# Two feed-forward layers on one core: high and low token halves in one 512-column matmul per weight block

### Which function is being tuned?

```python
def sq_relu_mlp(h, up_w, down_w):
    return jnp.square(jax.nn.relu(h @ up_w)) @ down_w
...
def swiglu(h, w_gate, w_up, w_down):
    return (jax.nn.silu(h @ w_gate) * (h @ w_up)) @ w_down
...
h = h + sq_relu_mlp(rmsnorm(h, norm_mlp_w), mlp_up_w, mlp_down_w)
...
x = x + swiglu(rms_norm(x, norm_ffn_g[l]), w_gate_ffn[l], w_up_ffn[l], w_down_ffn[l])
```

### What does the change do?

High and low tokens lie side by side in one tile `xs`. Per weight block, one matmul with the high weight streams both (512 columns, a whole PSUM bank: high product in the first half, rest in the second), and a second with the low weight and the high tokens adds into the second half. The halves are added afterwards: ACT copies the second half out of PSUM, and DVE adds the first half to it. In the squared-ReLU layer DVE then does ReLU and square in one instruction, ACT copies its result to `ff_h`, and the weight splits of that iteration come ahead of those last steps. Each feature block takes a bank of its own, so a slab takes two banks; in the gated layer every gate slab uses the first pair and every up slab the second, the first group included. The definitions of the new semaphores are left out.

```diff
@@ -183,8 +183,8 @@
         w_hi = new("w_hi", [P, RING, SLAB], F32R)
         w_lo = new("w_lo", [P, RING, SLAB], F32R)
         h = new("h", [P, TB, D])
-        xh = new("xh", [P, KD, S], F32R)
-        xl = new("xl", [P, KD, S], F32R)
+        xs = new("xs", [P, KD, 2, S], F32R)
+        xh, xl = xs[:, :, 0, :], xs[:, :, 1, :]
         xn0 = cursor[0]
         xn = new("xn", [P, TB, D])
         gain = new("gain", [P, D])
...
@@ -315,6 +315,12 @@
         def feat(b):
             return ps[:, 4 + b, :]
 
+        def pair_main(b):
+            return ps[:, 4 + b:6 + b, 0:S]
+
+        def pair_rest(b):
+            return ps[:, 4 + b:6 + b, S:2 * S]
+
         def blocks(x):
             return x.rearrange("p (t n) -> p t n", n=S)
 
...
@@ -600,6 +608,20 @@
                                  (xt[0][:, k, :], xt[1][:, k, :]), k == 0, k == nk - 1)
                 mm.then_inc(slab_used, 1)
 
+            def form_a_wide(i, bank, xt, step=0, ready=None):
+
+                pe.wait_ge(lo_done, i + 1 + step)
+                wh, wl = slab(i, 256)
+                for b in range(2):
+                    o = feat(bank + b)
+                    for k in range(KD):
+                        if ready and b == 0:
+                            ready(k)
+                        c = slice(b * P, (b + 1) * P)
+                        pe.matmul(o, wh[:, k, c], xt[:, k, :, :].rearrange("p e t -> p (e t)"), start=k == 0, stop=False)
+                        mm = pe.matmul(o[:, S:2 * S], wl[:, k, c], xt[:, k, 0, :], start=False, stop=k == KD - 1)
+                mm.then_inc(slab_used, 1)
+
             def form_b_rows(i, k0, xt, tbs, first, last, step=0, n=D):
 
                 pe.wait_ge(lo_done, i + 1 + step)
...
@@ -875,8 +897,8 @@
                     if first:
                         pe.wait_ge(xo_lo, 4)
                     else:
-                        pe.wait_ge(relu_ready, 2 * g - 1 + c)
-                    form_a(i + c, (c,), x_t, step=step, ready=raw_ready(R_MLP) if first and c == 0 else None)
+                        pe.wait_ge(up_sum, 2 * g - 1 + c)
+                    form_a_wide(i + c, 2 * c, xs, step=step, ready=raw_ready(R_MLP) if first and c == 0 else None)
                 u_t = (ff_h, ff_l)
                 two = 0 if first else 2 * g
                 if last:
...
@@ -1027,31 +1049,31 @@
 
             raw_transpose(R_FF2, 1, UPD[I_O2])
 
-            def glu_in(i, banks=(0, 1), gate_done=None, up_done=None, step=0, ready=None):
-                if gate_done is not None:
-                    pe.wait_ge(glu_in_ready, gate_done)
-                form_a(i, banks[:1], x_t, step=step, ready=ready)
-                if up_done is not None:
-                    pe.wait_ge(glu_ready, up_done)
-                form_a(i + 1, banks[1:], x_t, step=step)
+            def glu_in(i, done=None, step=0, ready=None):
+                if done is not None:
+                    pe.wait_ge(gate_sum, done)
+                form_a_wide(i, 0, xs, step=step, ready=ready)
+                if done is not None:
+                    pe.wait_ge(glu_up_sum, done)
+                form_a_wide(i + 1, 2, xs, step=step)
 
             def glu_out(i, done, first=False, step=0):
                 pe.wait_ge(glu_lo, done)
                 form_b_rows(i, 0, (ff_h, ff_l), (0, 1), first, False, step=step).then_inc(slab_used, 1)
 
             pe.wait_ge(xo_lo, 8)
-            glu_in(I_FF2, (2, 3), ready=raw_ready(R_FF2))
+            glu_in(I_FF2, ready=raw_ready(R_FF2))
             spread(2, tok(0))
-            glu_in(ff2_gate(1))
+            glu_in(ff2_gate(1), done=1)
             pe.wait_ge(row_ready, 3)
             glu_out(ff2_gate(1) + 2, 1, first=True)
-            glu_in(ff2_gate(2), gate_done=2, up_done=2)
+            glu_in(ff2_gate(2), done=2)
             glu_out(ff2_gate(2) + 2, 2)
             with pe.Fori(0, G2 - 4) as t:
-                glu_in(ff2_gate(3), gate_done=t + 3, up_done=t + 3, step=3 * t)
+                glu_in(ff2_gate(3), done=t + 3, step=3 * t)
                 glu_out(ff2_gate(3) + 2, t + 3, step=3 * t)
 
-            glu_in(ff2_gate(G2 - 1), gate_done=G2 - 1, up_done=G2 - 1)
+            glu_in(ff2_gate(G2 - 1), done=G2 - 1)
             for tb in range(TB):
                 pe.wait_ge(glu_lo, G2 - 1)
                 mm = form_b_rows(N_SLABS - 2, 0, (ff_h, ff_l), (tb,), False, False)
...
@@ -1314,12 +1336,12 @@
                 for c in range(2):
                     act.wait_ge(slab_used, I_FF1 + c + 1 + step)
                     if not first:
-                        act.wait_ge(ff_lo, two - 1 + c)
-                    act.activation(ff_r[:, c, :], feat(c), ACT.Relu).then_inc(relu_ready, 1)
-                    act.wait_ge(relu_ready, two + c + 1)
-                    act.activation(ff_h[:, 2 * c:2 * c + 2, :], blocks(ff_r[:, c, :]), ACT.Square).then_inc(ff_hi, 1)
+                        act.wait_ge(up_sum, two - 1 + c)
+                    act.activation(blocks(ff_r[:, c, :]), pair_rest(2 * c), ACT.Copy).then_inc(up_rest, 1)
                     if splits:
                         hi(I_FF1 + 4 + c, step, 0 if first else g)
+                    act.wait_ge(relu_sq, two + c + 1)
+                    act.activation(ff_h[:, 2 * c:2 * c + 2, :], blocks(ff_u[:, c, :]), ACT.Copy).then_inc(ff_hi, 1)
                 if splits:
                     for c in range(2, 4):
                         hi(I_FF1 + 4 + c, step, 0 if first else g)
...
@@ -1489,12 +1511,20 @@
                     hi(N_SLABS - 1)
                 elif not first:
                     hi(nxt, step, turn)
+                act.wait_ge(slab_used, i + 1 + step)
+                if not first:
+                    act.wait_ge(glu_up_sum, g)
+                act.activation(blocks(ff_r[:, 1, :]), pair_rest(0), ACT.Copy).then_inc(gate_rest, 1)
                 act.wait_ge(glu_in_ready, g + 1)
                 if not first:
                     act.wait_ge(glu_ready, g)
                 act.activation(ff_r[:, 0, :], ff_u[:, 1, :], ACT.Silu).then_inc(silu_ready, 1)
                 if not first and not last:
                     hi(nxt + 1, step, turn)
+                act.wait_ge(slab_used, i + 2 + step)
+                act.wait_ge(gate_sum, g + 1)
+                act.activation(blocks(ff_r[:, 1, :]), pair_rest(2), ACT.Copy).then_inc(glu_up_rest, 1)
+                if not first and not last:
                     act.wait_ge(slab_used, i + 3 + step)
                 act.wait_ge(glu_ready, g + 1)
                 act.activation(ff_h[:, 2:4, :] if last else ff_h[:, 0:2, :], blocks(ff_u[:, 0, :]), ACT.Copy).then_inc(glu_hi, 1)
...
@@ -1885,14 +1915,16 @@
                 step = 0 if first else 4 * g
                 two = 0 if first else 2 * g
                 for c in range(2):
-                    dve.wait_ge(relu_ready, two + c + 1)
-                    dve.tensor_tensor(ff_u[:, c, :], ff_r[:, c, :], ff_r[:, c, :], ALU.mult).then_inc(relu_sq, 1)
+                    dve.wait_ge(up_rest, two + c + 1)
+                    dve.tensor_tensor(blocks(ff_u[:, c, :]), pair_main(2 * c), blocks(ff_r[:, c, :]), ALU.add).then_inc(up_sum, 1)
+                    dve.wait_ge(up_sum, two + c + 1)
+                    dve.scalar_tensor_tensor(ff_u[:, c, :], ff_u[:, c, :], 0.0, ff_u[:, c, :], ALU.max, ALU.mult).then_inc(relu_sq, 1)
+                    if splits:
+                        lo(I_FF1 + 4 + c, step)
                     dve.wait_ge(relu_sq, two + c + 1)
                     dve.wait_ge(ff_hi, two + c + 1)
                     f = slice(2 * c, 2 * c + 2)
                     dve.tensor_tensor(ff_l[:, f, :], blocks(ff_u[:, c, :]), ff_h[:, f, :].bitcast(F32), ALU.subtract).then_inc(ff_lo, 1)
-                    if splits:
-                        lo(I_FF1 + 4 + c, step)
                 if splits:
                     for c in range(2, 4):
                         lo(I_FF1 + 4 + c, step)
...
@@ -2150,19 +2182,25 @@
             def glu(g, i, first=False, last=False, step=0):
 
                 nxt = ff2_gate(1) if first else i + 3
-                dve.wait_ge(slab_used, i + 1 + step)
+                dve.wait_ge(gate_rest, g + 1)
+                if not first:
+                    dve.wait_ge(silu_ready, g)
+                dve.tensor_tensor(blocks(ff_u[:, 1, :]), pair_main(0), blocks(ff_r[:, 1, :]), ALU.add).then_inc(gate_sum, 1)
                 if first:
                     dve.wait_ge(row_ready, 3)
-                dve.tensor_tensor(blocks(ff_u[:, 1, :]), blocks(feat(2 if first else 0)), row_of_scales(0), ALU.mult).then_inc(glu_in_ready, 1)
+                dve.wait_ge(gate_sum, g + 1)
+                dve.tensor_tensor(blocks(ff_u[:, 1, :]), blocks(ff_u[:, 1, :]), row_of_scales(0), ALU.mult).then_inc(glu_in_ready, 1)
                 if last:
                     lo(N_SLABS - 1)
                 elif not first:
                     lo(nxt, step)
-                dve.wait_ge(silu_ready, g + 1)
-                dve.wait_ge(slab_used, i + 2 + step)
```

(10 more changed lines are left out.)

### What did one profiled run look like?

How to read it: one execution, slowest core, us unless ns; L and a number is a source line. 1 busy time by engine, 2 the same in 40 slices (tenths; PEclk the granted TensorE clock), 3 DMA queues, 4 the chain that set the end, 5 groups by cost and what they waited for, 6 DMA issues and landing times.

```text
span 986.0 us, 15562 instructions
## 1 busy us (share of the span) xinstructions
PE 942.2 (96%) x6364; PEld 864.7 (88%) x6364; DVE 660.5 (67%) x869; ACT 495.9 (50%) x590; POOL 104.8 (11%) x125
## 2 busy tenths in 40 slices
PE   5997988899999999999999999999999999999996
PEld 5987967788888889989999999998999899999995
DVE  4889998885854554568578866768657564555555
ACT  6685644754644444446455565536445363344341
POOL 2187882010000000000000000000000000000000
PEclk9997999999999999999999999999999999999998
DMA  9933325361565655535635564636552336565531
GB/s 311 306 118 117 114 86 192 105 216 64 176 209 173 193 187 189 194 129 187 209 127 183 171 207 138 211 129 235 180 194 97 128 97 203 171 189 194 170 128 43
DMA packets 111776, 164.47 MB, mean 167 GB/s; under 512 B 2777, under 2 KB 89513, under 8 KB 111721
## 3 DMA queue, kind: packets, MB, share of 16 engines
q1 hardware_dynamic: 110600, 159.76, 49.2%
q0 software_dynamic: 1120, 3.93, 1.2%
HBM read 162.64 MB, written 1.05 MB: 166 GB/s over the span
## 4 chain that ended last, share of the span: by engine, by line
PE 80%; DVE 14%; ACT 3%; issue 1%; DMA 1%; SPq 0%; POOL 0%; DVEq 0%; ACTq 0%; POOLq 0%
PE ps L576 26%; PE ps L577 25%; PE ps L578 25%; DVE w_lo L1534 4%; DVE c_acc L1672 4%; DMA w_ring<-in_w_in 1%; PE ps L668 1%; DVE xl L1560 1%; ACT xh L1102 1%; ACT w_hi L1079 0%; PE ps L704 0%; DVE n_y L1538 0%; PE ps L929 0%; PE ps L842 0%; DVE s_dec L1738 0%
## 5 line engine op out<-in xcount | busy, mean ns | idle before, releaser
L1534 DVE TENSOR_TENSOR w_lo<-w_ring,w_hi 128x2048 fp32r<-128x2048 f32 x148 | 345.3, 2341 | 147.3 <-ACT w_hi L1079 146.4
L576 PE MATMUL ps<-xh,w_hi 128*128 128x256 f32 x1216 | 346.7, 285 | 6.9 <-DVE xl L1560 5.6
L1079 ACT ACTIVATE w_hi<-w_ring 128x2048 fp32r<-128x2048 f32 x148 | 280.7, 1910 | 129.1 <-PE ps L578 128.4
L578 PE MATMUL ps<-xh,w_lo 128*128 128x256 f32 x1216 | 344.7, 283 | 0.0
L577 PE MATMUL ps<-xl,w_hi 128*128 128x256 f32 x1216 | 344.6, 283 | 0.0
L576 PEld LDWEIGHTS ps<-xh,w_hi 128*128 128x128 f32 x1216 | 233.8, 192 | 10.4 <-DVE w_lo L1633 4.9
L577 PEld LDWEIGHTS ps<-xl,w_hi 128*128 128x128 f32 x1216 | 233.8, 192 | 0.8
L578 PEld LDWEIGHTS ps<-xh,w_lo 128*128 128x128 f32 x1216 | 233.8, 192 | 0.0
L576 PE MATMUL ps<-w_hi,ff_h 128*128 128x512 f32 x216 | 85.6, 396 | 0.0
L577 PE MATMUL ps<-w_lo,ff_h 128*128 128x512 f32 x216 | 85.6, 396 | 0.0
L578 PE MATMUL ps<-w_hi,ff_l 128*128 128x512 f32 x216 | 85.6, 396 | 0.0
(11 more groups left out here) (319 smaller groups left out, 1260.5 us busy)
## 6 DMA issues: line engine op xcount, KB each, us to landing
w_ring<-in_w_in SPq DMA_DIRECT2D x37, 1024.0 KB, 5.2
w_ring<-in_mlp_up_w SPq DMA_DIRECT2D x16, 1024.0 KB, 5.4
w_ring<-in_mlp_down_w SPq DMA_DIRECT2D x16, 1024.0 KB, 4.9
w_ring<-in_w_gate_ffn SPq DMA_DIRECT2D x11, 1024.0 KB, 5.5
w_ring<-in_w_up_ffn SPq DMA_DIRECT2D x11, 1024.0 KB, 5.4
w_ring<-in_w_down_ffn SPq DMA_DIRECT2D x11, 1024.0 KB, 4.8
w_ring<-in_xkv_w SPq DMA_DIRECT2D x8, 1024.0 KB, 5.5
w_ring<-in_w_out SPq DMA_DIRECT2D x8, 1024.0 KB, 4.9
```

The costliest lines, as they stand in the source:

```text
L576: pe.matmul(o, lh, rh, start=first, stop=False)
L578: return pe.matmul(o, ll, rh, start=False, stop=last)
L1079: act.activation(w_hi[:, s, :], w_ring[:, s, :], ACT.Copy).then_inc(hi_done, 1)
L1534: dve.tensor_tensor(w_lo[:, s, :], w_ring[:, s, :], w_hi[:, s, :].bitcast(F32), ALU.subtract).then_inc(lo_done, 1)
```

### How fast was the old version?

| What | Before |
| --- | --- |
| time, median of three (range) | 988.98 us (986.37 to 990.34) |
| profiled execution: span, first to last instruction | 986.0 us, the profile's own time for it |
| TensorE (PE) busy | 942.2 us, 96% |
| weight load (PEld) busy | 864.7 us, 88% |
| VectorE (DVE) busy | 660.5 us, 67% |
| ScalarE (ACT) busy | 495.9 us, 50% |
| chain that ended last: PE / DVE / ACT | 80% / 14% / 3% |
| stretch 264.0 to 284.6 us: PE busy, granted clock | 20.60 us of 20.60, 1.00 |
| stretch 868.5 to 885.0 us: PE busy, granted clock | 16.50 us of 16.50, 1.00 |

### Did it help?

Run time went up by 0.59%.

The changed kernel took 993.86 us (median of six, 991.02 to 997.43) against 988.47 us: ratio 1.0059, 95% interval 1.0042 to 1.0075. It is 0.6% slower. Repeated beside the last experiment it took 992.78 us against 989.24 us, ratio 1.0042 (1.0028 to 1.0057).

A forecast was written before the change was run, and what follows sets the result against it. It took TensorE to bound both feed-forward loops, its matmuls starting back to back. Its terms, -3.6 + 2.1 + 1.0 + 1.4 + 2.0 = +2.9 us, gave 992 us from 988.98, range 986 to 998.

The forecast's parts named there:

- Streaming: Both feed-forward loops: a triple of 0.360 us becomes 0.354 us; 608 x 0.006 = 3.6 us removed, all on the path.
- The way to a faster kernel that it named: Wide matmuls start near 0.227 us apart and the chains hide: -8 us, 981 us; faster by over 0.5% given 0.10.
- The first squared-ReLU group: Squared-ReLU loop: counted among seven groups that each lose about 0.3 us to the eviction chain, 2.1 us together.
- Six further squared-ReLU groups: Squared-ReLU loop: the others of the seven groups, each losing about 0.3 us because the chain isn't quite hidden.
- the 5.9 it wrote: Squared-ReLU loop: copy, two weight splits, subtraction and signalling take about 5.9 us from slab end to ff_l, against 5.67 us.
- Last squared-ReLU group: End of squared-ReLU loop: only 12 down matmuls (2.8 us) cover a chain of about 3.8 us; 1.0 us lost.
- Start of the gated stage: Second gate slab reuses the first one's bank, waiting for row copy, ACT copy and DVE add; 2.0 us lost.
- Last gated group: End of gated loop: too few down matmuls cover the chain, as in the last squared-ReLU group; 1.4 us lost.
- the added copies and adds: Steady gated loop: ACT copy (0.60 us) and DVE add (0.69 us) per slab stay off the path; down slab trails a group.
- The rival that the change lowers the clock everywhere: Experiments' rival, whole kernel: new layout or wide matmuls lower the granted clock, evictions matter little; no chance given.

The follow-up runs named there:

- the last experiment: Changed kernel with ff_h and ff_l put back ahead of the next weights' splits in the first squared-ReLU group alone; 989.56 us, ratio 1.0010.

### Why was the prediction right in direction and near in size, and which of its steps missed?

The main cause of the slowdown is the longer chain from the matmul's bank to the low half of the activations, with the next weights' splits put into it. At the edges of the two loops nothing covers it, and TensorE waits. With the order of those steps put back in the squared-ReLU loop, and everything else of the change kept, the kernel took 987.85 us against 988.69, a ratio of 1.0002 where the changed kernel has 1.0059 and, repeated, 1.0042; by the profiles that order is worth 4.3 us. With the wide matmuls and the old, shorter evictions (the low products left out of the sum) it took 983.85 us, ratio 0.9952. With the new evictions and three 256-column matmuls it took 996.19 us, ratio 1.0079.

The prediction was 992 us (+2.9 us, a saving of 3.6 us against 6.5 us of waits). Measured were 993.86 us and, repeated, 992.78 us, +0.6% and +0.4%. Direction and range held, and so did its account that the streaming gain is small and the edges lose more. That the sum came within 2 us is luck in part: the saving was 3.1 us larger than its term, and the first squared-ReLU group lost 4.0 us more than its term. What was far off:

- **Streaming, taken as 0.006 us for each of 608 triples, 3.6 us.** It measured 12.9 ns for a pair in the squared-ReLU groups and 9.8 ns on average in the gated ones, 6.7 us in all. The prediction added a spacing of 512-column matmuls from the down slabs (0.234 us) to one of 256 columns in a row of such (0.120 us); alternating, a pair takes 0.353 us in some groups, as the prediction had it, and 0.347 us in the others. The way to a faster kernel that it named, wide matmuls that start closer and save some 8 us, came about in this half; the other half, that the longer chains hide, did not. The Trainium skill, page "TensorE: Matmul & The Clock Gate", section "Wait — 56ns, not 53.3ns?", puts a fixed cost of about 2.5 ns on a matmul at the full clock; by it the 608 matmuls fewer would save an estimated 1.5 us. The trace of these fp32r matmuls, each with a weight load of its own, doesn't agree: 9.8 to 12.9 ns for each one that goes, on average over a loop.
- **The first squared-ReLU group, taken as one of seven that lose 0.3 us.** This is the step that failed. TensorE waited 2.4 and 2.6 us there in the two profiles. The prediction laid the chain out as in a steady group, where DVE is idle when a slab ends. In the first group DVE still has the token scales and a weight split to do, so the add began 2.3 us after ACT's copy had ended, and the next split then stood ahead of the subtraction. The stage up to the first down slab grew by 2.33 us although its matmuls got faster by 0.4. With the clock below that is a loss of 4.3 us in place of 0.3.
- **The clock, not in the sum at all.** As the wait ended, TensorE restarted at a granted clock of 0.51 for 3.4 us, 1.2 GHz in place of 2.4; the group's 48 down matmuls took 12.66 us from first start to last instead of 11.1. That is 1.55 us more. With the old order in this group alone the wait was 1.0 us, the clock stayed at 1.00, and the time fell by 3.2 us, from 992.78 to 989.56 us, by the profiles by 2.1 us of 4.3; the six groups behind it make up most of the rest. The Trainium skill, same page, section "HAM oscillation — how this bites in real kernels", describes a kernel in which the wait between bursts of matmuls puts the engine back to half clock, so that the next burst starts slow. The trace agrees for these waits of 2.4 and 2.6 us, and shows no fall after waits of 1.0, 1.3 and 1.7 us. Above that the length alone doesn't settle it: 2.0 us of idle time at one place ahead of these layers were followed by a fall in five of eight profiles, and 2.9 us in the kernel before by none.

The other terms came near:

- **Six further squared-ReLU groups at 0.3 us.** A group took 22.67 us in the changed kernel and 22.34 us with the wide matmuls and the old evictions: 0.33 us. With the old order it took 22.38 us, so the weight split in the chain is the cause. That the term fits is luck in part: the prediction's steps add up to 5.8 us and not to the 5.9 it wrote, which against its 5.67 us of matmuls would have been 0.1 us a group. Measured were 5.75 us from the start of the second up slab to the first down matmul against 5.55 to 5.65 us of matmuls, and some 0.1 us more because the matmul behind the one that waited starts 0.33 us after it and not 0.23.
- **Last squared-ReLU group, 1.0 us.** The stage grew by 1.44 us, with the order put back too; the weight splits that the change moved are not in it, so it is the added copy and add. TensorE waited 0.79 us for `ff_l` after the 12 covering matmuls and 0.32 us for `h` ahead of the transposes behind them, where the kernel before did not wait; the rest is not broken down.
- **Start of the gated stage, 2.0 us.** The wait is 1.69 us in the profile, and the stage grew by 1.3 to 1.5 us; with 64 pairs at 9.8 ns saved in it (0.6 us) the loss is about 2.0 us.
- **Last gated group, 1.4 us.** It measured 1.0 us, of which a wait of 0.72 us for `ff_l`.

In the gated loop itself the added copies and adds cost nothing: nine groups took 151.26 us (151.45 us in the second execution) with the new evictions and 151.26 us with the old ones, since a down slab there uses the activations of the group before.

The prediction gave a change within half a per cent a chance of 0.58, and a slower kernel than that 0.32. The two measurements, 0.59% and 0.42% slower, lie on both sides of the bound and don't decide between them.

The rival that the change lowers the clock everywhere was not borne out: the new layout alone measured 988.73 us against 988.69, and the 5.2 us that the first profile lost ahead of the feed-forward were absent in the second one of the same kernel. The gain of 9.8 ns in the gated loop is a mean of two kinds of groups that alternate: one with a pair every 0.347 us, as in the squared-ReLU groups with the old evictions, one with a pair every 0.353 us. Why they alternate is left open.

### What carries over to other kernels?

Merging matmuls that stream the same number of columns saved little here (10 to 13 ns for each matmul that went); what it adds to the eviction has to be laid out against TensorE's work at each first group, last group and start of a stage separately, with what the other engines still have to do there, and not at a steady group alone. Where engines run in program order, put the steps that TensorE waits for ahead of the splits for later slabs: here that order was worth 4 us of 990, as much as the whole loss. When a wait of TensorE as long as the one here (2.4 us) is added, look at the granted clock behind it too: here that cost another 1.55 us in both profiles.

### What did the runs show of the hardware?

After idle stretches of TensorE of 2.4 and 2.6 us ahead of the first down slab the granted clock was 0.51 for the next 3.4 us, a loss of 1.55 us on top of the wait; after 1.0 and 1.3 us there, and after 1.7 us at the start of the gated stage, it stayed at 1.00. Elsewhere the same kind of stretch went both ways: after 2.0 us at one place the clock fell in five of eight profiles, and after 2.9 us in the kernel before it stayed at 1.00. A 512-column and a 256-column fp32r matmul in alternation, each with its own weight load, start a pair every 0.347 us or every 0.353 us, one mean for a whole group; the 0.234 and 0.120 us of each kind in a row add up to 0.354. With wide matmuls the gated groups alternate between the two (16.72 and 16.91 us), where before each took 17.12 us; no run here explains that. Behind a wait the second 512-column matmul starts 0.33 us after the first, where it is 0.23 us in a row.
